# Clearing a stage's semaphores during the next stage, with the last-store waits on the engines that need them

**Trace summary.** The page is one execution under the profiler, slowest core; times in us unless marked ns, Lnnn a source line. Parts: engine busy times, 40 slices in busy tenths (PEclk is TensorE's granted clock), DMA queues, the critical chain, the costliest instruction groups (busy, mean ns, idle before and its releaser), DMA issues. The chain is left out here.

```text
span 3503.7 us, 39989 instructions
## 1 busy us (share of the span) xinstructions
PE 3288.9 (94%) x16088; PEld 2554.8 (73%) x16088; DVE 2107.6 (60%) x1830; ACT 1409.9 (40%) x1295; POOL 363.4 (10%) x429
## 2 busy tenths in 40 slices
PE   6889999999998899997999999939999999999995
PEld 4678878888886899986888888725666666666663
DVE  3336555555553677763232243257888888888886
ACT  3122212221211444442121222236777777777774
POOL 0020010010100000000011111030112111111102
PEclk8999999999999999999999999969999999999997
DMA  9465545465542211106253444168999999999996
GB/s 376 179 171 201 186 169 190 152 236 190 203 172 91 82 37 42 36 22 258 103 192 132 144 165 147 58 253 309 377 396 380 388 398 387 385 397 396 384 404 230
DMA packets 142462, 790.13 MB, mean 226 GB/s; under 512 B 18992, under 2 KB 30288, under 8 KB 61408
## 3 DMA queue, kind: packets, MB, share of 16 engines
q1 hardware_dynamic: 101680, 668.72, 49.6%
q0 software_dynamic: 40656, 119.60, 11.2%
HBM read 720.39 MB, written 67.86 MB: 225 GB/s over the span
## 5 line engine op out<-in xcount | busy, mean ns | idle before, releaser
L99 DVE TENSOR_TENSOR w_lo<-w_stage,w_hi 128x2048 fp32r<-128x2048 f32 x384 | 880.1, 2296 | 141.9 <-ACT w_hi L94 141.9
L94 ACT ACTIVATE w_hi<-w_stage 128x2048 fp32r<-128x2048 f32 x384 | 736.8, 1920 | 307.6 <-PE e_ps L106 307.5
L104 PE MATMUL i_ps<-w_hi,hT_hi 128*128 128x512 f32 (+1 forms) x1440 | 568.5, 395 | 25.0 <-DVE hT_lo L561 12.9
L105 PE MATMUL i_ps<-w_lo,hT_hi 128*128 128x512 f32 (+1 forms) x1440 | 559.2, 388 | 0.0
L106 PE MATMUL i_ps<-w_hi,hT_lo 128*128 128x512 f32 (+1 forms) x1440 | 558.9, 388 | 0.0
L104 PE MATMUL e_ps<-w_hi,xgT_hi 128*80 128x512 f32 x1024 | 404.3, 395 | 2.5 <-DVE xgT_lo L2038 2.3
L105 PE MATMUL e_ps<-w_lo,xgT_hi 128*80 128x512 f32 x1024 | 404.0, 395 | 0.0
L106 PE MATMUL e_ps<-w_hi,xgT_lo 128*80 128x512 f32 x1024 | 401.6, 392 | 0.0
L104 PE MATMUL p_ps<-w_hi,xT_hi 128*128 128x512 f32 x960 | 378.6, 394 | 17.8 <-DVE xT_lo L1534 17.8
L106 PE MATMUL p_ps<-w_hi,xT_lo 128*128 128x512 f32 x960 | 374.9, 391 | 0.0
L105 PE MATMUL p_ps<-w_lo,xT_hi 128*128 128x512 f32 x960 | 374.6, 390 | 0.0
(11 more groups left out here) (322 smaller groups left out, 4438.2 us busy)
## 6 DMA issues: line engine op xcount, KB each, us to landing
w_stage<-in_w_e SPq DMA_DIRECT2D x384, 1024.0 KB, 8.5
w_stage<-in_w_ada SPq DMA_DIRECT2D x96, 1024.0 KB, 6.4
w_raw<-in_w_in SPq DMA_DIRECT2D x64, 1024.0 KB, 4.8
w_stage<-in_w_o_gm SPq DMA_DIRECT2D x16, 1024.0 KB, 7.5
w_stage<-in_w_o_mla SPq DMA_DIRECT2D x16, 1024.0 KB, 5.1
w_stage<-in_w_out SPq DMA_DIRECT2D x16, 1024.0 KB, 4.8
acts<-evacuated POOLq DMA_DIRECT2D x60, 256.0 KB, 4.4
side<-acts POOLq DMA_DIRECT2D x40, 256.0 KB, 5.5
```

Source lines behind the costliest of these rows:

```text
L94: act.activation(dst, src, ACT.Copy).then_inc(st.hi, 1)
L99: dve.tensor_tensor(dst, src, hi.bitcast(F32), ALU.subtract).then_inc(st.split, 1)
L104: pe.matmul(out, x_hi, w_hi, start=first, stop=False)
L105: pe.matmul(out, x_hi, w_lo, start=False, stop=False)
```

**Timings so far.**

- time, median of 3 runs: 3505.09 us (3504.83 to 3505.77)
- the profiled execution: its time, its span: 3505.53 us, 3503.7 us
- TensorE busy: 3288.9 us (94%)
- VectorE busy: 2107.6 us (60%)
- ScalarE busy: 1409.9 us (40%)
- GpSimd busy: 363.4 us (10%)
- mean granted TensorE clock: 0.970 of full speed

**Computes.**

```python
h = rms(x, g_attn) * (1 + sc1) + sh1                       # mod = silu(c) @ w_ada + b_ada gives sh, sc, gate
q_a, kv_c, k_r, gu, gv, ga, gb = split(h @ w_in)            # front
q = rms(q_a) @ w_qb; k, v = ckv @ w_uk, ckv @ w_uv          # heads: 16 heads, 2-D rotary, 256 cached keys
o = softmax(q k^T) @ v
o_a = o @ w_o_mla; o_b = (gelu(gu) * mix(rms(gelu(gv)))) @ w_o_gm   # projects
x = x + gate1 * ((sigmoid(ga) * o_a + sigmoid(gb) * o_b) @ w_out)
h2 = rms(x, g_ffn) * (1 + sc2) + sh2
x = x + gate2 * ec_moe(h2, w_router, w_e1, w_e3, w_e2)      # experts: 16, each takes its top 64 + 16 tokens
y = rms(x, g_final)                                         # outputs: y, and the context's ckv and k_r
```

**Patch.**

`phase_semaphores` no longer clears on leaving a stage; it only puts the stage's list of semaphores on `M.finished`. The next stage allocates its own semaphores first, so they have other numbers, and then calls `clear_finished`, which has GpSimd clear the list, with no meeting behind it, before it goes into its block. After the last stage one clear and one meeting remain. The wait for the front's last stores leaves the front and stands in the heads, on GpSimd at its end and on ScalarE before its first turned tile; the wait for the last stores of the heads' outputs leaves the heads and stands in projects, on SyncE before the load that reads them and on ScalarE before the first two weight splits, which overwrite their source. The definition of `n_stores` moves up and does not change.

```diff
--- before.py
+++ after.py
@@ -68,19 +68,22 @@
         return t
 
 
-def phase_semaphores(ctx, nc):
+def phase_semaphores(ctx, nc, M):
 
     made = []
-
-    def release():
-        nc.clear_and_free_semaphores(made)
-        nc.all_engine_barrier()
-    ctx.callback(release)
+    ctx.callback(lambda: M.finished.append(made))
 
     def sem(name):
         made.append(nc.alloc_semaphore(name))
         return made[-1]
     return sem
+
+
+def clear_finished(nc, M):
+
+
+    while M.finished:
+        nc.clear_and_free_semaphores(M.finished.pop())
 
 
 def load_piece(sp, st, n, slot, dst, src):
@@ -218,8 +221,12 @@
     assert len(ADA2_AT) == BLOCKS * KT
 
     with ExitStack() as ctx:
-        sem = phase_semaphores(ctx, nc)
+        sem = phase_semaphores(ctx, nc, M)
         ps = [ctx.enter_context(nc.psum_tensor(f"i_ps{b}", [P, NC], F32)) for b in range(8)]
+        def n_stores(c):
+
+            return min(max(c - GV, 0), 4) + max(c - GA, 0)
+
         ident0, ident_ok, pack_in, c_sil, c_zero, c_ok, one0, one_ok = (
             sem(n) for n in ("ident0", "ident_ok", "pack_in", "c_sil", "c_zero", "c_ok", "one0", "one_ok"))
         x_in = [sem(f"x_in{b}") for b in range(3)]
@@ -237,19 +244,17 @@
         ctx_out, gv_in, back_in = M.pool_sem("ctx_out"), M.pool_sem("gv_in"), M.pool_sem("qk_back_in")
         q_out, kv_out = ([M.pool_sem(f"{n}{b}") for b in range(2)] for n in ("q_out", "kv_out"))
         g_out = [M.pool_sem(f"gm_out{t}") for t in range(TT)]
+        M.front_stored = [(st_sem[t], 16 * n_stores(N_CH)) for t in range(TT)] + [(mod_out, 64 * BLOCKS)]
         q_sq, q_var, q_std, q_inv, q_hat, q_tr, q_hi, q_lo = (sem(f"q_{n}") for n in ("sq", "var", "std", "inv", "hat", "tr", "hi", "lo"))
         k_sq, k_var, k_std, k_inv, k_hat, k_tr, k_hi, k_lo = (sem(f"k_{n}") for n in ("sq", "var", "std", "inv", "hat", "tr", "hi", "lo"))
         rot_part, rot = sem("k_rot_part"), sem("k_rot")
         g_sq, g_sum, g_var, g_std, g_inv, g_hat, g_mm, g_mix, g_tr, g_ev = (
             sem(f"gm_{n}") for n in ("sq", "sum", "var", "std", "inv", "hat", "mm", "mix", "tr", "ev"))
+        clear_finished(nc, M)
         block = ctx.enter_context(nc.Block())
 
         def w_piece(t, n):
             return t[:, n % 2, 0:KG * WIDTH[n // KG]]
-
-        def n_stores(c):
-
-            return min(max(c - GV, 0), 4) + max(c - GA, 0)
 
         def wait_chunk(engine, c, t):
 
@@ -398,9 +403,6 @@
                 if c == 13:
                     mod_store(2)
             mod_store(3)
-            for t in range(TT):
-                pool.wait_ge(st_sem[t], 16 * n_stores(N_CH))
-            pool.wait_ge(mod_out, 64 * BLOCKS)
             pool.wait_ge(back_in, 64)
 
         @block.scalar
@@ -904,8 +906,10 @@
         rot_part, rot_sum, e_hi, e_lo = sem("rot_part"), sem("rot_sum"), sem("part_hi"), sem("part_lo")
         s_done, mx_ok, neg_ok, exp_ok, inv_ok, p_ok, t_done, pt_hi, pt_lo, o_done, o_ev = (
             sem(n) for n in ("s_done", "mx_ok", "neg_ok", "exp_ok", "inv_ok", "p_ok", "t_done", "pt_hi", "pt_lo", "o_done", "o_ev"))
-        o_out, tab_in = [sem("o_out0"), sem("o_out1")], sem("tab_in")
+        o_out, tab_in = [M.pool_sem("o_out0"), M.pool_sem("o_out1")], sem("tab_in")
+        M.o_out = o_out
         kv_in, kv_full = M.pool_sem("kv_in"), sem("kv_full_in")
+        clear_finished(nc, M)
         block = ctx.enter_context(nc.Block())
 
 
@@ -959,14 +963,14 @@
                     load_head(a + 3)
                 sp.wait_ge(o_ev, a + 1)
                 sp.dma_start(M.oaT[bass.ts(a, D_V), :], o_sb[a % 2][:]).then_inc(o_out[a % 2], 16)
-            for b in range(2):
-                sp.wait_ge(o_out[b], 16 * (HEADS // 2))
 
         @block.gpsimd
         def _(pool):
             pool.dma_start(ckvT_hi[:], M.kvT_hi_d[:, 0:2, :]).then_inc(kv_in, 16)
             pool.dma_start(ckvT_lo[:], M.kvT_lo_d[:, 0:2, :]).then_inc(kv_in, 16)
             pool.wait_ge(kv_in, 32)
+            for stored, n in M.front_stored:
+                pool.wait_ge(stored, n)
 
         @block.scalar
         def _(act):
@@ -1004,6 +1008,9 @@
 
             def turn_hi(a, u):
                 act.wait_ge(t_done, tile(a, u))
+                if a == 0 and u == 0:
+                    for stored, n in M.front_stored:
+                        act.wait_ge(stored, n)
                 if u == 0:
                     if a >= 2:
                         act.wait_ge(o_done, a - 1)
@@ -1322,7 +1329,7 @@
     N_PIECES = 3 * PER
 
     with ExitStack() as ctx:
-        new = phase_semaphores(ctx, nc)
+        new = phase_semaphores(ctx, nc, M)
         sem = lambda n: new(f"proj_{n}")
         ps = [ctx.enter_context(nc.psum_tensor(f"p_ps{b}", [P, NC], F32)) for b in range(8)]
         w_in, w_h, w_split, w_used = [sem(f"w_in{b}") for b in range(4)], sem("w_hi"), sem("w_split"), sem("w_used")
@@ -1366,6 +1374,9 @@
             def load_x(s, g):
                 if x_at(s, g) >= 2:
                     sp.wait_ge(x_l, x_at(s, g) - 1)
+                if s == MLA and g == 0:
+                    for b in range(2):
+                        sp.wait_ge(M.o_out[b], 16 * (HEADS // 2))
                 if s == OUT:
                     for b in range(2):
                         sp.wait_ge(turn_out[b], 16 * ((TT * (g + 1) + 1 - b) // 2))
@@ -1455,6 +1466,8 @@
                 act.wait_ge(w_in[n % 4], 16 * (n // 4 + 1))
                 if n >= 2:
                     act.wait_ge(w_used, n - 1)
+                else:
+                    act.wait_ge(M.o_out[n], 16 * (HEADS // 2))
                 act.activation(W.hi[:, n % 2, :], stage(n), ACT.Copy).then_inc(w_h, 1)
 
             def x_part(s, g):
@@ -2345,6 +2359,7 @@
 def build(nc, I, O, phases=99):
     outer = ExitStack()
     M, W = Names(), Names()
+    M.finished = []
 
     M.pool_sem = lambda name: outer.enter_context(nc.semaphore(name))
     keep = Map(nc, SBUF_FROM)
@@ -2376,6 +2391,8 @@
             lambda: phase_experts(nc, M, I, W, O)]
     for phase in todo[:phases]:
         phase()
+    clear_finished(nc, M)
+    nc.all_engine_barrier()
     outer.close()
```

**Forecast.** Gaps at stage changes, from last work to SyncE's first load, were taken to set the end; savings of 6.8, 2.2 and 3.0 us make 12, with half a microsecond allowed for the moved clear: 3493.5 us, range 3490 to 3499.

**After the run.** The edit hardly moved the run time (-0.14%).

The changed kernel takes 3500.87 us (median) against 3505.66 us for the kernel before, a ratio of 0.9986 (95% interval 0.9979 to 0.9992): 4.8 us are gone, where 12 were forecast and the range ended at 3499. One of the 22 runs of the changed kernel took 18386 us; it is left out of the ratio, and nothing on record tells why it was slow. The profiled execution has a span of 3500.0 us (3503.7 before).

What follows compares the result with a forecast made beforehand.

Steps and rivals of the forecast that it cites:

- that the engines stand still together between two stages: At each stage change, the time from one stage's last work to the next stage's first load sets the end.
- the split of the gaps: Front to heads, 8.3 us: 2.3 store landing, about 6 meetings and clear; heads to projects, 3.4: 2.2 landing, 1.5 the rest.
- What would be left in each gap: At each of the three stage changes one meeting of all engines stays, 0.8 to 1.5 us.
- The savings forecast as 6.8, 2.2 and 3.0 us: Gaps less one meeting: front to heads 8.3 - 1.5, heads to projects 3.4 - 1.2, projects to experts 4.5 - 1.5.
- The size of 12 us for the three gaps: Sum of the savings at the three stage changes, 6.8, 2.2 and 3.0 us.
- the waits for the last stores cost nothing at their new places: In the next stages, the moved waits find their stores landed long before, at no cost.
- the moved clear hides on GpSimd: At GpSimd's next stage start, delayed first transfers hide behind the first weight split and loads; half a microsecond taken off.
- The strongest other way: Long gaps mostly entry into next stage's code: saves landings, 2.3 + 2.2, and a little meeting; 3500 us; within 0.2% given 0.16.

**Why the prediction was wrong.**

The forecast was 3493.5 us, 12 us less than before; measured were 3500.87 us, 4.8 us less. The main cause: GpSimd's drain at the end of the front's and projects' blocks, 5.6 to 6.3 us long, holds the meeting of all engines, and the change leaves it where it was. With GpSimd's drain left out of these two block ends, on top of the change, the kernel took 3492.51 us, 12.2 us less than the kernel before, and both gaps, from the last work of one stage to the first load of the next, closed to under 0.6 us.

Point by point:

- What bounds the kernel there: that the engines stand still together between two stages, and that a shorter gap moves the next stage's first load forward by as much, was right.
- The step that failed is the split of the gaps. Of the 8.3 us at the end of the front, 2.3 were put down to the landing of the last store and the remaining 6 to the meetings and the clear. (The 2.3 counts from a store's issue, the gap from the end of the issue.) The records show, from the end of the last store issue: 1.4 us until the stores had landed, 5.6 us of GpSimd's drain, and 1.1 us for the clear with the second meeting. The drain is no part of the change.
- The numbers of the kernel before could have shown it. It had found that two meetings and the clear fitted in 1.5 us at the end of the heads; the same two meetings and a clear could not cost 6 us at the front and 4.5 us after projects unless the clears differed by a factor, and the trace has the range clears at 0.04 to 0.27 us each. What differs between the stages is GpSimd: in the heads it issues 2 DMAs and its drain, of 0.2 us, is over 430 us before the stage ends, while in the front and in projects it issues some 150 each, nearly to the end, and its drain starts only then.
- What would be left in each gap was taken as one meeting of 0.8 to 1.5 us. A meeting with the entry into the next stage took 0.4 us after the heads. What is left in the other two gaps is 5.9 and 3.5 us, because the drain is in them. The savings forecast as 6.8, 2.2 and 3.0 us came out as 2.4, 3.0 and 1.0 us.
- The size of 12 us for the three gaps was thus 6.4 in the traces, and 4.8 (2.8 to 7.4) in the times. The difference between the two is within what single executions scatter: with the same instructions the heads took 442.8 us in one profile and 445.6 in the other, at granted clocks that read 0.97 and 0.96.
- That the waits for the last stores cost nothing at their new places agrees with the trace at the heads' end: the last store had landed at 1580.5, and the first weight split that stands behind the wait started at 1584.2, when its load had landed. That load itself took 5.2 us to land instead of 4.8; in the five kernels with the moved waits projects took 715.3 to 716.3 us, against 714.5 before, so a part of the gain may be lost there. That the moved clear hides on GpSimd agrees too: its range clears at the start of the heads end at 1133.8, and GpSimd's loads behind them are issued at 1134.3, 1.2 us after SyncE's.
- The strongest other way that the prediction named, the entry into the next stage's code filling the long gaps, gave 3500 us with only the landings and a little of a meeting saved. The time was nearly that, the cause was not, so the match is luck: with the drain gone, the entry is no more than 0.6 us.

What makes the drain long is shown in part. It is not the landing of the last stores: in the kernel before GpSimd had waited for that, and the drain behind it took 5.6 us at the front's end and 5.9 at that of projects. It is not a fixed price either: with a second drain placed where GpSimd was off the path, just ahead of the last stores of the front, of projects and of the experts, the drains at the ends fell from 6.3, 5.9 and 4.9 us to 2.1, 0.5 and 0.4 us, and the kernel took 3486.36 us, 18.4 us less than before. The drains at the blocks' ends took 0.2 us after 2 DMA issues since the last drain, 0.4 after 4, 0.5 after 5, about 1.5 past the end of the last of 9, 4.9 after 59, and 5.6 to 5.9 after about 150.

A rule in the number of issues is not shown, though. The added drains took 5.5 us after 140 issues, 9.3 after 149 and 7.1 after 54, and where the block's drain was left out, the drains ahead of the range clears took only 0.62 and 0.06 us after 150 and 155 issues, and the long one did not come later. Whether those are drains of another kind, and what a drain inside a block does in its time, no record shows; that stays open.

The Trainium skill, in "Perfetto Trace Analysis", section "DMA Instruction — SWDGE (GPSIMD)", says that the end which the profiler gives a DMA issued by GpSimd is that of descriptor generation, not of the data's arrival. The trace agrees: the last four stores' issues end at 1128.94 and the wait for them passes about 1.2 us later. The Trainium skill, in "VectorE: DVE Perf Modes", section "The DRAIN you can't avoid", also tells of a boilerplate DRAIN of about 12 ns on all five engines, from the runtime's preamble and postamble. The drains here are the program's own, and none of those told of is such a one: they run from 7 ns, SyncE's in a meeting, to 6.3 us, GpSimd's at the front's end. So a drain's length has to be read for each place and engine.

**What to carry to other kernels.**

When engines stand still at a stage's end, split the gap by the sequencers' own records (drains, semaphore events, range clears) before pricing what a change takes out; the timeline of busy instructions shows only an empty stretch. If GpSimd's drain at a block's end holds the others, there are three ways out, each measured on top of the change by the medians against the kernel before: a drain earlier, at three places off the path, was worth 13.6 us (11.7 by the gaps); the drain left out of two block ends 7.4 us, though what it guards no run here shows; and the front's last stores issued by SyncE 5.0 us. Deferring three clears and moving two waits gave 4.8. And a gap that is short at one place and long at another is a question: look for what differs between the two before spreading one price over both.

**What the runs showed of the hardware.**

- GpSimd's drain at a block's end was 0.2 us after 2 DMA issues and 5.6 to 6.3 us after about 150, also when their stores had landed, while SyncE's, right after four stores, was 0.2 us. One more drain some time before it cut it to between 0.4 and 2.1 us.
- Left out at a block's end, the long drain did not come back: the drains ahead of the range clears took 0.62 us at most.
- A meeting of all five engines with the entry into the next stage took 0.4 us where no drain held it; a clear of a stage's semaphores with a second meeting 1.0 to 1.2 us, with range clears of 0.04 to 0.27 us each.
- The same instructions of the heads took 442.2 to 445.6 us over the six profiled kernels, so a change of some microseconds in a gap should be read from the gap and not from one span.
